# NSA attention steps with scores two ahead, rotary swap by shuffle, and expert bias rows after the NSA part

### What does this kernel compute?

```python
def partial_rope(x, pos):          # first 32 of 128 dimensions
    x1, x2 = xr[..., :half], xr[..., half:]
    rot = jnp.concatenate([x1 * cos - x2 * sin, x2 * cos + x1 * sin], axis=-1)

def masked_softmax(s, mask):
    s = jnp.where(mask, s.astype(jnp.float32), NEG_INF)
    m = jnp.max(s, axis=-1, keepdims=True)
    p = jnp.where(mask, jnp.exp(s - m), 0.0)
    return p / jnp.maximum(jnp.sum(p, axis=-1, keepdims=True), 1e-30)

# nsa_attention, per block of 128 queries: three branches, gated and summed
s_c = jnp.einsum('bqgrd,bngd->bgrqn', qb, kc) * scale        # compressed keys (15)
s_s = jnp.einsum('bqgrd,bgqkd->bgrqk', qrb, ks) * scale      # selected keys (here all four blocks)
s_w = jnp.einsum('bqgrd,bkgd->bgrqk', qrb, kw) * scale       # window (here the whole past)
return gts[..., 0:1] * o_c + gts[..., 1:2] * o_s + gts[..., 2:3] * o_w

# moe_ffn, per expert
gu = xb @ w_gu[e] + b_gu[e]
y = clamped_swiglu(gu) @ w_dn[e] + b_dn[e]
```

### What does the change do?

Rotary: the matmul against a signed permutation goes, VectorE swaps the halves with `stream_shuffle`, and the sign moves into the sine table. NSA steps: the scores of steps 0 and 1 are issued in and after the compressed branch, those of step i+2 in step i; VectorE adds the causal mask in PSUM, on the last 128 columns alone, and reduces from PSUM; ScalarE takes the exponentials from PSUM with the scale. Bias rows: GpSimd waits for `pv_ok` 4 (the end of the NSA part) and not for `w1_act` 2. In the diff, code that only moved is left out.

```diff
-    r[m + half, R_ROT + m] = -1 ; r[m, R_ROT + m + half] = 1
-    r[:, R_SIN:R_SIN + SEQ] = np.tile(np.sin(ang), (2, 1))
+    r[:, R_SIN:R_SIN + SEQ] = np.concatenate([-np.sin(ang), np.sin(ang)], 0)
...
 # TensorE
-            def rotate(r):
-                if r >= 2:
-                    pe.wait_ge(s["rope_ok"], r - 1)
-                src = ...
-                mm(PB[2 + r % 2][0:ROT, :], R[:, R_ROT:R_ROT + ROT], src...).then_inc(s["rope_mm"], 1)
             compress(0)
-            for r in range(2):
-                rotate(r)
             compress(1)
-            for r in range(2, 4):
-                rotate(r)
             fold(0)
             compress(2)
-            for r in range(4, 6):
-                rotate(r)
             compress(3)
...
+            def scores(i):
+                st = steps[i]
+                w = st["n"] * P
+                if i >= 2:
+                    pe.wait_ge(s["ex_ok"], i - 1)
+                for h in range(REP):
+                    o = 1024 + 2 * (i % 2) * 512 + h * w
+                    last = mm(psum[:, o:o + w], st["q"](h), st["k"](h)[:, 0:w])
+                last.then_inc(s["sc_mm"], 1)
+            pe.wait_ge(s["rope_ok"], 6)
+            scores(0)
             pe.wait_ge(s["w2_ok"], 1)
...
             fill(cs_goal)
+            pe.wait_ge(s["cs_max"], 1)
+            scores(1)
             pe.wait_ge(s["cs_ok"], 1)
...
-            scores(0)
             for g in range(GROUPS):
                 for j in range(4):
                     i = 4 * g + j
-                    if i < 7:
-                        scores(i + 1)
                     fill(step_goal[i][0])
+                    if i < 6:
+                        scores(i + 2)
                     turned(i)
                     fill(step_goal[i][1])
...
 # ScalarE
             out(cs_goal)
+            exps(0)
             act.wait_ge(s["cs_max"], 1)
             fn(sc, sc, ACT.Exp).then_inc(s["cs_exp"], 1)
...
-                    src, scale = (st["S"][:, h, 0:w], 1.0) if i < 8 else (psum[:, o:o + w], SCALE)
-                    last = fn(st["S"][:, h, 0:w], src, ACT.Exp, scale=scale, ...)
+                    last = fn(st["S"][:, h, 0:w], psum[:, o:o + w], ACT.Exp, scale=SCALE, ...)
...
-            exps(0)
+            exps(1)
             for g in range(GROUPS):
                 for j in range(4):
                     i = 4 * g + j
-                    if i < 7:
-                        exps(i + 1)
                     out(step_goal[i][0])
                     turned(i)
+                    if i < 6:
+                        exps(i + 2)
                     out(step_goal[i][1])
 # VectorE
-                dve.wait_ge(s["rope_mm"], r + 1)
+                dve.stream_shuffle(rt2, src, [*range(ROT // 2, ROT), *range(ROT // 2)])
                 tt(rt1, src, mid(cos, 2), ALU.mult)
-                tt(rt2, PB[2 + r % 2][0:ROT, :]..., mid(sin, 2), ALU.mult)
+                dr()
+                tt(rt2, rt2, mid(sin, 2), ALU.mult)
...
             def maxima(i):
...
                 dve.wait_ge(s["sc_mm"], i + 1)
-                if i >= 2:
-                    dve.wait_ge(s["tp_mm"], i - 1)
...
                 if i < 8:
-                    m = C[:, K_CAUSAL - (n - 1) * P:K_CAUSAL + P]
-                    stt(dst, src, SCALE, mid(m, REP), ALU.mult, ALU.add).then_inc(s["sc_read"], 1)
+                    tt(sco[:, :, w - P:w], sco[:, :, w - P:w], mid(C[:, K_CAUSAL:K_CAUSAL + P], REP), ALU.add)
                     dr()
-                dve.tensor_reduce(smx[:, i % 2, :], dst if i < 8 else src, AX.X, ALU.max)
+                dve.tensor_reduce(smx[:, i % 2, :], sco, AX.X, ALU.max)
                 dr()
-                ts(smx[:, i % 2, :], smx[:, i % 2, :], -1.0 if i < 8 else -SCALE, ALU.mult).then_inc(s["mx_ok"], 1)
+                ts(smx[:, i % 2, :], smx[:, i % 2, :], -SCALE, ALU.mult).then_inc(s["mx_ok"], 1)
...
             maxima(0)            # ahead of the compressed branch's work; maxima(1) behind it
             for i in range(8):
-                if i < 7:
-                    maxima(i + 1)
                 weights(i)
+                if i < 6:
+                    maxima(i + 2)
 # GpSimd
-            pool.wait_ge(s["w1_act"], 2)
+            pool.wait_ge(s["pv_ok"], 4)
             for c in range(3):
```

More of the change, by code:

```diff
@@ L49 @@
 C_MB = C_MA + D
-K_ID, K_TRIU, K_STRICT, K_ONES, K_ZERO, K_CAUSAL, K_IOTA, K_CMPA = (P * i for i in range(8))
+K_ID, K_TRIU, K_STRICT, K_ONES, K_CAUSAL, K_IOTA, K_CMPA = (P * i for i in range(7))
 K_CMPM = K_CMPA + TT * NCMP
@@ L58 @@
 NK = K_EPS + 1
-R_ROT, R_COS, R_SIN = 0, ROT, ROT + SEQ
-NR = ROT + 2 * SEQ
+R_COS, R_SIN = 0, SEQ
+NR = 2 * SEQ
 SLOT = 256
@@ L87, in constants @@
     half = ROT // 2
-    for m in range(half):
-        r[m + half, R_ROT + m] = -1
-        r[m, R_ROT + m + half] = 1
     freq = np.exp(np.float32(-math.log(500000.0)) * np.arange(half, dtype=np.float32) * np.float32(2.0 / ROT))
@@ L310, in build @@
         u_mm u_ok w_ok s_mm s_ok ws_mm vn_ok o_mm sqo_ok so_mm lno_ok oa_ok
-        blk_ok h1_ok sel_mm s1g_ok w1_act w2_mm w2_ok qcopy rope_mm rope_ok
-        sc_mm sc_read mx_ok ex_ok pn_ok tp_mm tp_taken cs_mm cs_max cs_exp cs_ok ct_mm ct_ok pv_mm pv_ok
+        blk_ok h1_ok sel_mm s1g_ok w1_act w2_mm w2_ok qcopy rope_ok
+        sc_mm mx_ok ex_ok pn_ok tp_mm tp_taken cs_mm cs_max cs_exp cs_ok ct_mm ct_ok pv_mm pv_ok
         xq_mm xq_ok
@@ L730, in fold @@
                 mm(PB[4 + v][:, SEQ:SEQ + GROUPS * NCMP], h1[:, v, :], C[:, K_SEL:K_SEL + GROUPS * NCMP]).then_inc(s["sel_mm"], 1)
-            def rotate(r):
-                if r >= 2:
-                    pe.wait_ge(s["rope_ok"], r - 1)
-                src = big[0:ROT, 8 + 2 * r:10 + 2 * r, :] if r < 4 else big[0:ROT, 20 + 2 * (r - 4):22 + 2 * (r - 4), :]
-                mm(PB[2 + r % 2][0:ROT, :], R[:, R_ROT:R_ROT + ROT], src.rearrange("p a b -> p (a b)")).then_inc(s["rope_mm"], 1)
             pe.wait_ge(s["oa_ok"], 4)
-            pe.wait_ge(s["rope_in"], 16)
             compress(0)
-            for r in range(2):
-                rotate(r)
             compress(1)
-            for r in range(2, 4):
-                rotate(r)
             fold(0)
             compress(2)
-            for r in range(4, 6):
-                rotate(r)
             compress(3)
@@ L1211, in _, with exps @@
             out(delta_goal)
+            def exps(i):
+                st = steps[i]
+                act.wait_ge(s["mx_ok"], i + 1)
+                w = st["n"] * P
+                for h in range(REP):
+                    o = 1024 + 2 * (i % 2) * 512 + h * w
+                    last = fn(st["S"][:, h, 0:w], psum[:, o:o + w], ACT.Exp, scale=SCALE, bias=smx[:, i % 2, h:h + 1], accum_out=ssum[:, i % 2, h:h + 1])
+                last.then_inc(s["ex_ok"], 1)
             act.preload_act_table(ACT.Sigmoid)
@@ L1247, in _ @@
                 out(ct_goal[r])
[L1249 to L1254, removed]
-                    src, scale = (st["S"][:, h, 0:w], 1.0) if i < 8 else (psum[:, o:o + w], SCALE)
-                    last = fn(st["S"][:, h, 0:w], src, ACT.Exp, scale=scale, bias=smx[:, i % 2, h:h + 1], accum_out=ssum[:, i % 2, h:h + 1])
-                last.then_inc(s["ex_ok"], 1)
             def turned(i):
@@ L1538, in _ @@
                 dst = qr[0:ROT, 2 * r:2 * r + 2, :] if r < 4 else src
-                dve.wait_ge(s["rope_mm"], r + 1)
+                dve.stream_shuffle(rt2, src, [*range(ROT // 2, ROT), *range(ROT // 2)])
                 tt(rt1, src, mid(cos, 2), ALU.mult)
-                tt(rt2, PB[2 + r % 2][0:ROT, :].rearrange("p (a b) -> p a b", b=SEQ), mid(sin, 2), ALU.mult)
+                dr()
+                tt(rt2, rt2, mid(sin, 2), ALU.mult)
                 dr()
@@ L1547, in _, with maxima, weights @@
                 tt(s1[:, v, :], s1g[:, v, :], PB[4 + v][:, SEQ:SEQ + GROUPS * NCMP], ALU.mult).then_inc(s["w1_act"], 1)
+            def maxima(i):
+                st = steps[i]
+                w = st["n"] * P
+                dve.wait_ge(s["sc_mm"], i + 1)
+                o = 1024 + 2 * (i % 2) * 512
+                sco = psum[:, o:o + REP * w].rearrange("p (a b) -> p a b", b=w)
+                if i < 8:
+                    tt(sco[:, :, w - P:w], sco[:, :, w - P:w], mid(C[:, K_CAUSAL:K_CAUSAL + P], REP), ALU.add)
+                    dr()
+                dve.tensor_reduce(smx[:, i % 2, :], sco, AX.X, ALU.max)
+                dr()
+                ts(smx[:, i % 2, :], smx[:, i % 2, :], -SCALE, ALU.mult).then_inc(s["mx_ok"], 1)
+            def weights(i):
+                st = steps[i]
+                dst = st["S"][:, :, 0:st["n"] * P]
+                r = ssum[:, i % 2, :]
+                dve.wait_ge(s["ex_ok"], i + 1)
+                dve.reciprocal(r, r)
+                dr()
+                if st["gate"] is not None:
+                    tt(r, r, st["gate"][:, :, 0], ALU.mult)
+                    dr()
+                tt(dst, dst, bc(r, st["n"] * P), ALU.mult).then_inc(s["pn_ok"], 1)
```

(13 more changed lines are left out.)

### What does the profiler show before the change?

How to read it: one execution, slowest core, us unless ns; L and a number is a source line. 1 busy time by engine, 2 the same in 40 slices (tenths; PEclk the granted TensorE clock), 3 DMA queues, 4 the chain that set the end, 5 groups by cost and what they waited for, 6 DMA issues and landing times.

```text
span 1489.2 us, 16869 instructions
## 1 busy us (share of the span) xinstructions
PE 1389.4 (93%) x7164; PEld 775.9 (52%) x7164; DVE 430.0 (29%) x858; ACT 212.5 (14%) x441; POOL 69.9 (5%) x69
## 2 busy tenths in 40 slices
PE   8999999998889999999999898998998998989986
PEld 7887978877778884344343233332332332333322
DVE  3654750143331232212222212211221222122213
ACT  3114213222340220000000000000000000000002
POOL 1212100005200000000000000000000000000000
PEclk9999999999999999999999999999999999999999
DMA  7452333363126838999999999999999999999994
GB/s 233 134 165 89 111 124 102 104 220 129 39 86 235 344 140 333 428 428 429 428 428 429 429 429 428 430 429 429 428 429 430 428 429 429 429 429 429 429 429 190
DMA packets 91885, 470.55 MB, mean 316 GB/s; under 512 B 8187, under 2 KB 63828, under 8 KB 67236
## 3 DMA queue, kind: packets, MB, share of 16 engines
q1 hardware_dynamic: 88500, 468.02, 77.0%
q0 software_dynamic: 656, 1.27, 0.3%
q10 hardware_dynamic: 2656, 0.19, 0.1%
HBM read 468.39 MB, written 1.05 MB: 315 GB/s over the span
## 4 chain that ended last, share of the span: by engine, by line
PE 56%; DMA 35%; DVE 6%; ACT 1%; issue 1%; DVEq 0%; ACTq 0%; SPq 0%
PE psum L475 55%; DMA early<-in_w_gate_up 20%; DMA ring<-in_w_gate_up 8%; DMA early<-in_w_down 5%; DVE early L1361 2%; PE psum L479 2%; DVE mb L1486 1%; DMA spare<-in_w_in 1%; DVE small L1587 1%; ACT early L1059 1%; DMA early<-in_mem 0%; DVE early L1367 0%; ACT big L1059 0%; DVE small L1364 0%; DVE small L1361 0%
## 5 line engine op out<-in xcount | busy, mean ns | idle before, releaser
L475 PE MATMUL psum<-early,big 128*64 128x512 f32 (+1 forms) x2096 | 468.0, 591 | 40.7 <-DMA early<-in_w_gate_up 21.6
L475 PEld LDWEIGHTS psum<-early,big 128*64 128x64 f32 (+1 forms) x2096 | 146.8, 138 | 325.1 <-issue 242.6
L475 PE MATMUL psum<-spare,ring 128*128 128x256 f32 (+1 forms) x1152 | 250.8, 377 | 3.4 <-ACT early L1059 3.4
L475 PEld LDWEIGHTS psum<-spare,ring 128*128 128x128 f32 x1152 | 211.8, 195 | 33.7 <-ACT early L1059 3.8
L475 PE MATMUL psum<-ring,big 128*64 128x512 f32 (+1 forms) x864 | 195.2, 548 | 12.9 <-DMA ring<-in_w_gate_up 7.7
L1364 DVE TENSOR_SCALAR big<-psum 128x512 f32<-128x512 f32 x64 | 41.3, 686 | 479.8 <-PE psum L475 479.8
L1059 ACT ACTIVATE big<-psum 128x512 f32<-128x512 f32 x108 | 62.6, 596 | 777.4 <-PE psum L475 402.6
L1361 DVE TENSOR_TENSOR X<-X,psum 128x1024 f32<-128x1024 f32 (+1 forms) x72 | 80.8, 1159 | 230.8 <-PE psum L475 230.8
L475 PEld LDWEIGHTS psum<-ring,big 128*64 128x64 f32 (+1 forms) x864 | 81.9, 149 | 110.3 <-issue 78.3
L475 PE MATMUL psum<-big 128*128 128x128 f32 (+1 forms) x768 | 128.1, 395 | 1.4 <-ACT big L1059 1.4
L475 PEld LDWEIGHTS psum<-big 128*128 128x128 f32 (+1 forms) x768 | 83.8, 193 | 54.1 <-issue 52.4
(11 more groups left out here) (169 smaller groups left out, 720.1 us busy)
## 6 DMA issues: line engine op xcount, KB each, us to landing
early<-in_w_gate_up SPq DMA_DIRECT2D x86, 2048.0 KB, 38.7
early<-in_w_down SPq DMA_DIRECT2D x43, 2048.0 KB, 40.2
ring<-in_w_gate_up SPq DMA_DIRECT2D x32, 2048.0 KB, 39.1
ring<-in_w_in SPq DMA_DIRECT2D x34, 1024.0 KB, 5.0
spare<-in_w_down SPq DMA_DIRECT2D x11, 2048.0 KB, 39.4
ring<-in_w_down SPq DMA_DIRECT2D x10, 2048.0 KB, 40.2
spare<-in_w_gate_up SPq DMA_DIRECT2D x10, 2048.0 KB, 37.5
ring<-in_xattn_w_kv SPq DMA_DIRECT2D x4, 1024.0 KB, 4.7
```

The costliest lines, as they stand in the source:

```text
L475: return pe.matmul(out, lhsT, rhs, start=start, stop=stop)
```

### How fast was the old version?

| | before |
|---|---|
| time, median of 3 runs | 1492.67 us (1490.49 to 1493.09) |
| profiled execution: time, span | 1490.97 us, 1489.2 us |
| busy: PE, DVE, ACT, POOL | 1389.4 (93%), 430.0 (29%), 212.5 (14%), 69.9 us (5%) |
| NSA part on PE (from the end of the delta rule to the last value product) | 301.6 to 440.0 us |
| PE busy in 363 to 440 us | 64.76 of 77 us |
| expert stage, 564 to 1489 us | DMA engines 0.98 busy, 417 GB/s |

### What happened to the run time?

The edit hardly moved the run time (-0.24%).

The kernel after took 1487.12 us (median of 10 runs, 1485.59 to 1488.71), the one before 1490.41 us (median of 10); the ratio is 0.9976, with a 95% interval of 0.9965 to 0.9986, and the medians differ by 3.3 us. The 1487.5 us of the prediction was nearly met; what follows shows that this rests on larger terms than it had on both sides. The profiled execution took 1485.59 us, its span is 1483.8 us, 5.4 us under that of before.

A forecast was written before the change was run, and what follows sets the result against it. TensorE was taken to set the time from about 300 to 560 us. Saving 17.5 us, a 10.1 us stall and 2 us of clock summed to -5.4 us: 1487.5 us predicted, range 1481 to 1493.5.

The forecast's parts named there:

- the NSA gain: NSA part: rotation matmuls and nearly all waits for VectorE go, together about 17.5 us on the path.
- the stall: Cross-attention query weights: queued behind four expert units that wait for the bias work, a new TensorE stall of about 10.1 us.
- the clock: After the new stall: 2 us added for a lower granted clock.
- TensorE sets the time in this region: About 300 to 560 us: a gap TensorE loses moves the later, weight-streaming expert stage as a whole.
- The rotation matmuls: Three pairs at 1.90 us each, 5.7 us of TensorE time, replaced by VectorE shuffles behind other work.
- Two steps of slack: NSA part: scores issued two steps ahead hide nearly all 12.6 us of waits for VectorE; half a microsecond stays.
- The bias work: GpSimd's 44.6 us of bias work starts after the NSA part, about 441 us, and ends at 485.7.
- The 60 us that the prediction feared: Bias work slowed by weight chunks and VectorE's mixing: stall 25 us, kernel near 1502 us; slower by over 0.2%: chance 0.12.

### Why was the prediction right, and what in it was wrong?

**The main cause.** The change shortened the NSA part by 23.7 us (138.34 to 114.68 us) and gave 14.1 us of it back in one new wait: the loads of four expert units wait for GpSimd's bias rows, which now end at 464.1 us, and the cross-attention query weights stand behind them in the queue. Another 2.2 us went in an expert stage that grew from 925.45 to 927.61 us, and 1.6 us in a later start of the NSA part. With the bias rows alone put back to their early place the kernel took 1473.68 us instead of 1487.12; with the bias rows late but the query weights issued ahead of the expert units, 1476.91 us. The time was forecast within 0.4 us, and this was partly luck. Of the terms, the NSA gain and the stall were too small by 6.2 and 4.0 us, the clock was too large by 1.7, and the expert stage and the start were missing; they cancelled to the same -5.4 us in the spans. And the forecast started from three runs of the kernel before at 1492.67 us, while ten have a median of 1490.41: the medians moved by 3.3 us and not by 5.4.

- **TensorE sets the time in this region, and a gap moves the expert stage whole.** Right. Where the bias rows were put back, the first expert product came 12.28 us earlier than after (543.91 against 556.19 us), and the span was 12.1 us shorter.
- **The rotation matmuls are worth their 5.7 us.** Right: the shuffle alone in the kernel before gave an NSA part 4.8 us shorter, 5.7 less a wait of 0.78 us for ScalarE that the matmuls had covered, and 1485.18 against 1490.99 us.
- **Two steps of slack hide nearly all of TensorE's 12.6 us of waits for VectorE.** Right: 0.4 us remain, where half a microsecond was expected. In the kernel before, 3.9 us of these waits came from GpSimd: two small VectorE instructions took 2.07 and 2.03 us instead of 0.17, each beside a GpSimd TENSOR_TENSOR of 2.12 us, and with the bias rows moved away alone the waits were 8.7 us. With the new step order and the bias rows early, such hold-ups, of up to 1.1 us here, cost 0.7 us in all. The Trainium skill, "SBUF — State Buffer", Who interferes with whom, says that VectorE and GpSimd share one pair of ports under an exclusive lock, that a VectorE instruction with two SBUF inputs contends with GpSimd's reads, and that beside a VectorE instruction in a two-port mode whoever comes first holds the pair for its whole instruction while the other waits in full; these times agree with that.
- **The gain of the NSA part, 17.5 us, was mis-sized:** it measured 23.7. The missing 6.2 us are not in the waits themselves. Some 5 are clock, in two stretches of the trace of before that the one after lacks. In the first, near 345 us at a granted 0.64 to 0.68, 28 matmuls of unrelated projections took 8.69 us and not 6.29, and 32 small ones before them 4.59 and not 3.64, together 3.35 us. This is luck of the trace: the stretch was absent in the kernel before with only the bias rows moved, and present in the new step order with the query weights first (an NSA part of 118.02 against 114.68 us), where no GpSimd work was near. The second, 1.73 us, goes with the waits: it stands right behind two waits for VectorE of 3.15 and 2.70 us, at a granted 0.66, and 12 matmuls took 4.65 us and not 2.92. It was the same 4.65 us in the kernel before with the shuffle alone, where the waits were 3.15 and 2.67 us, and absent with the bias rows moved alone, where they were 1.37 and 0.83 us. GpSimd's work beside it does not do it alone: in the new step order with the bias rows early GpSimd was busy for 3.98 of the same 5 us, and the clock stayed at 1.00. The prediction priced these waits without the clock that they cost. Of the remaining 1.1 us no cause was found.
- **The bias work takes 44.6 us at its late place.** Right: 45.3 us. The 60 us that the prediction feared, from loads and copies meeting the weight chunks and VectorE's mixing, did not come.
- **The new stall, 10.1 us, was mis-sized:** 14.1 us in the kernel after, 13.4 us in the kernel before with only the bias rows late. The position of the wait and its cause were as forecast. Its size went by 424 GB/s for the 9.4 MB of four expert units and one query chunk, 22.3 us; from issue (464.3 us) to landing (489.96) it was 25.7 us, since the first 6 us moved 1.6 MB, where 424 GB/s is 2.5, and the last 5 us ran at 349 GB/s. The bias work's 0.7 us did the rest.
- **2 us for the clock behind the stall.** Right at the spot, wrong in sum: the clock fell to 0.50 in the wait, and the first query matmuls took 5.68 instead of 3.74 us. But from there to the first expert product both kernels took nearly the same, 66.1 and 65.8 us. The loss behind the next wait, 3.3 us for VectorE, is in both; but the one before had one more stretch, at a granted 0.66 from 550 to 555 us, where 8 matmuls took 3.34 and not 1.97 us. That stretch is absent only in the two traces of the kernel after, and nothing shows that the change removed it.
- **Left out: the table sizes.** The prediction read the smaller constant tables as nothing. With the old sizes restored in the kernel after, the expert stage took 925.52 us again, against 927.60 without. The time was 1483.76 against 1488.62 us, of which the runs show only these 2.1 us to be the tables'.

What stays open: why the NSA part began 1.6 us later in the kernel after (the start lies between 301.6 and 304.1 us over the eight traces; a wait for ScalarE near 35 us was 3.1 to 3.4 us in four traces with the old table sizes and 5.3 to 7.1 us in four with the new), and how much of the expert stage's 2 us is SBUF and how much HBM.

### What carries over to other kernels?

Work that is "off the path" still gates whatever waits for it: before moving it, follow the semaphore it signals to the queue that waits, and read what stands behind that wait in the same queue; here two chunks of 1 MB behind four units of 2 MB cost a wait of 14 us, and the kernel gained 13.4 us with the work moved back and 10.2 us with the chunks moved ahead. More slack at the consumer can hide the contention of a side engine, here 3.9 us of waits against 0.7, so the reason for moving the side work may vanish with the other half of the same change. A wait of about 3 us may also cost clock in the matmuls behind it: look there before you price it. And time a change of buffer or table sizes by itself, since a kernel bound by its weight stream may answer to that.

### What was not expected of the hardware?

Two constant tables, smaller by 64 KB and by 4 KB, made the weight stream of the later stage 0.2% slower: 927.6 to 927.9 us in four traces with the small tables, 925.5 to 925.6 us in four with the large ones.

The granted clock fell near 345 us, to 0.50, 0.57 and 0.64 in the lowest window of 5 us, while TensorE had been busy without a gap for more than 30 us, in three of eight traces, in both step orders and with or without GpSimd work beside it; each such stretch cost about 3.4 us. In all three the clock fell within the 32 small score products of 15 columns (the compressed branch); in the other five traces the same products ran at 1.00. What triggers it was not found.
